# Eight merge gate columns: from the rounds of a tile to the stretch behind them

**Profile.** How to read it: one execution, slowest core, us unless ns; L and a number is a source line. 1 busy time by engine, 2 the same in 40 slices (tenths; PEclk the granted TensorE clock), 3 DMA queues, 4 the chain that set the end, 5 groups by cost and what they waited for, 6 DMA issues and landing times.

```text
span 1919.0 us, 26569 instructions; the slowest of 8 cores (1911.4 to 1919.0 us)
## 1 busy us (share of the span) xinstructions
PE 1492.3 (78%) x8548; PEld 775.6 (40%) x8682; DVE 1334.9 (70%) x1971; ACT 1123.5 (59%) x2066; POOL 224.8 (12%) x258
## 2 busy tenths in 40 slices
PE   2647574564787969998879799886979998787997
PEld 2223232232343447754335444443444444334543
DVE  1477777767579657838895695779649766975792
ACT  2578787786377545525883663478446536773551
POOL 4022221212022100000211000022100001210000
PEclk9878778776799989999989899999989999899999
DMA  9999999598621332444215244421423651225242
GB/s 242 177 136 106 137 99 137 75 153 172 214 88 67 120 122 96 171 174 132 88 66 176 88 175 177 155 89 65 139 103 137 214 181 39 88 88 198 91 174 88
DMA packets 81821, 251.27 MB, mean 131 GB/s; under 512 B 5650, under 2 KB 52114, under 8 KB 60308
## 3 DMA queue, kind: packets, MB, share of 16 engines
q1 hardware_dynamic: 33844, 210.73, 31.9%
q0 software_dynamic: 47840, 38.83, 18.9%
HBM read 274.74 MB, written 47.19 MB: 168 GB/s over the span
## 4 chain that ended last, share of the span: by engine, by line
PE 51%; issue 17%; DVE 16%; ACT 12%; DMA 2%; POOL 1%; DVEq 0%; ACTq 0%; SPq 0%; another core or an unknown queue 0%; POOLq 0%
PE ps_pair L360 18%; PE ps_pair L676 13%; PE ps_pair L788 8%; DVE s_gen L1246 6%; ACT s_gen L819 5%; PE ps_pair L440 3%; PE ps_pair L673 2%; DVE s_gen L1243 2%; ACT s_junk L819 2%; DVE s_ssm_state L1243 2%; DVE s_x_tok L1246 2%; PE ps_pair L554 1%; ACT L819 1%; DMA s_rowb<-rowb 1%; DVE s_h_tok L1246 1%
## 5 line engine op out<-in xcount | busy, mean ns | idle before, releaser
L1246 DVE SCALAR_TENSOR_TENSOR s_gen<-ps_pair,s_cvec,s_gen 128x509 f32<-128x509 f32 (+2 forms) x720 | 486.7, 744 | 63.7 <-ACT s_edge L819 61.2
L360 PE MATMUL ps_pair<-s_hT,s_slot 128*128 128x512 bf16 (+1 forms) x1613 | 396.1, 405 | 85.9 <-DVE s_gen L1246 56.2
L819 ACT ACTIVATE s_gen<-ps_pair,s_cvec 128x512 f32<-128x512 f32 x304 | 219.6, 774 | 193.7 <-PE ps_pair L676 88.3
L360 PEld LDWEIGHTS ps_pair<-s_hT,s_slot 128*128 128x128 bf16 x1664 | 168.2, 104 | 304.3 <-issue 143.7
L676 PE MATMUL ps_pair<-s_hT,s_slot 128*128 128x512 bf16 (+1 forms) x1275 | 252.9, 358 | 1.1
L676 PEld LDWEIGHTS ps_pair<-s_hT,s_slot 128*128 128x128 bf16 x1296 | 127.5, 98 | 125.4
L788 PE MATMUL ps_pair<-s_slot,s_regA 128*128 128x512 bf16 x749 | 168.1, 379 | 7.0 <-DVE s_gen L1246 5.0
L360 PE MATMUL ps_pair<-s_regB,s_slot 128*128 128x512 bf16 (+2 forms) x570 | 126.1, 370 | 21.9 <-DVE s_dtv L1243 10.5
L819 ACT ACT_TABLE_LOAD x91 | 116.8, 1283 | 41.3 <-DVE s_gen L1246 13.0
L819 ACT ACTIVATE s_junk<-ps_pair 128x512 bf16<-128x512 f32 (+2 forms) x49 | 36.4, 743 | 172.0 <-PE ps_pair L554 89.5
L819 ACT ACTIVATE s_gen<-s_gen,s_cst 128x512 f32<-128x512 f32 x192 | 136.0, 773 | 0.4
(11 more groups left out here) (190 smaller groups left out, 2204.5 us busy)
## 6 DMA issues: line engine op xcount, KB each, us to landing
s_slot<-wscr SPq DMA_DIRECT2D x160, 1024.0 KB, 6.7
s_x_tok<-x SPq DMA_DIRECT2D x36, 512.0 KB, 9.1
wscr<-w_up POOLq DMA_DIRECT2D x12, 1024.0 KB, 45.5
out<-s_x_tok SPq DMA_DIRECT2D x16, 512.0 KB, 4.0
wscr<-w_down POOLq DMA_DIRECT2D x6, 1024.0 KB, 67.6
s_gen<-x SPq DMA_DIRECT2D x12, 512.0 KB, 6.9
s_slot<-w_in POOLq DMA_DIRECT2D x4, 1024.0 KB, 50.5
wscr<-s_slot SPq DMA_DIRECT2D x4, 1024.0 KB, 12.5
```

Source lines behind the costliest of these rows:

```text
L360: mm = pe.do.matmul(out, w[:, kc, co:co + 128], act_T[:, kc, cs], start=(kc == 0), stop=(kc == 7))
L819: return act.do.activation(out=out, in_=in_, func=func, **kw)
L1246: return dve.do.scalar_tensor_tensor(out=out, in0=a, scalar=s, in1=b, op0=op0, op1=op1)
```

**Old kernel.**

- median of 3 runs: 1920.85 us (1919.64 to 1921.99)
- profiled execution, slowest core: 1920.95 us
- its span in the trace: 1919.0 us
- TensorE busy: 1492.3 us (78%)
- VectorE busy: 1334.9 us (70%)
- ScalarE busy: 1123.5 us (59%)
- last tile, 1678.00 to 1694.00 us: VectorE, ScalarE, TensorE busy: 15.68, 13.17, 9.96 of 16.00 us
- last tile, 1694.00 to 1705.10 us: VectorE, ScalarE, TensorE busy, granted clock: 9.12, 7.56, 9.45 of 11.10 us, 0.77
- last tile, 1717.10 to 1748.30 us: TensorE busy, granted clock: 31.04 of 31.20 us, 1.00

**Task.**

```
h = RMSNorm_pre(x)
u = h @ W_in      # [ssd z | ssd x,B,C | ssd dt | lru gate branch ly | lru x branch lx | merge gates g]
y_a = SSD mixer(z, xBC, dt)                   # chunked scan, gated norm
y_b = gelu(ly) * RG_LRU(conv4(lx))
m   = sigmoid(g_a) * (y_a @ P_a) + sigmoid(g_b) * (y_b @ P_b)
x   = x + RMSNorm_post(m @ W_out)
x   = x + RMSNorm_post2(GeGLU(conv3(RMSNorm_pre2(x) @ W_up)) @ W_down)
```

**Change tried.** On TensorE columns 0 to 3 leave the rounds and stand in a row behind the last round's state product, ahead of columns 4 to 7; they use bank pairs 0, 1, 0, 1. On ScalarE the tanh of columns 0 to 3 moves behind the last round's norm, ahead of columns 4 and 5. The two weight groups are named later, so that they are loaded later. The work itself stays the same.

```diff
@@ own_tile of TensorE
             front(ti, 0)
             yk, yw = weights(ti, "ly", 0)
             ly_pair(ti, 0, yw, 1)
-            gk, gw = weights(ti, "mg", 0)
-            gates(ti, 0, gw, 0)
             y_off(ti, 0)
...
                 front(ti, r + 1)
-                if r == 1:
-                    gk, gw = weights(ti, "mg", 1)
-                gates(ti, r + 1, gw, 0)
-                tally.same(("w_free", gk), ("mg", ti, r + 1))
                 y_off(ti, r + 1)
...
             state_in(ti, 3)
+            for m in range(4):
+                if m % 2 == 0:
+                    gk, gw = weights(ti, "mg", m // 2)
+                gates(ti, m, gw, m % 2)
+                tally.same(("w_free", gk), ("mg", ti, m))
             k2, w2 = weights(ti, "mg", 2)
             gates(ti, 4, w2, 0)
             gates(ti, 5, w2, 1)
@@ own_tile of ScalarE
             ly_out(ti, 0)
-            gates_out(ti, 0)
             lru_gates(ti, 0)
...
                     ly_out(ti, r + 1)
-                    gates_out(ti, r + 1)
                     y_T_out(ti, r)
                     lru_gates(ti, r + 1)
-            gates_out(ti, 4)
-            gates_out(ti, 5)
+            for m in range(6):
+                gates_out(ti, m)
             y_T_out(ti, 3)
             gates_out(ti, 6)
             gates_out(ti, 7)
```

**After the run.** Run time went up by 2.2%.

Moving four of the eight gate columns makes the kernel slower. It took 1962.56 and 1964.74 us, against 1920.85 us before; the ratio is 1.0223, with a 95% interval of 1.0193 to 1.0253. All times and ratios here leave out executions in which one die ran at a visibly lower clock than the other, which is why only two stand for the changed kernel.

A forecast was written before the change was run, and what follows sets the result against it. VectorE was taken to bound the rounds, TensorE the stretch behind: about 8.5 us per tile back against 17.3 lost, up to 2.3 more by clock; net 8.8 to 11.1, 35 to 44 over four tiles: 1961 us, range 1944 to 1973.

The forecast's parts named there:

- the 8.5 us per tile of the forecast: Rounds of an own tile: total won back by taking four gate columns out, about 8.5 us per tile.
- Ahead of the first round some 3 us come back: Before the first round: half of the 6.89 us TensorE block is a gate column; removing it returns some 3 us.
- In the three later rounds VectorE wins back no more than its wait: Three later rounds: a column costs TensorE 5.8 us, but VectorE regains at most 2 us each, less in the first.
- Behind the rounds four columns are 13.8 us of TensorE: Behind the rounds: four more columns at 3.45 us each add 13.8 us on TensorE, which had 0.95 us idle left.
- A new wait of 4.3 us: Behind the rounds: column 2 needs bank pair 0 again, which ScalarE empties late; TensorE idles 4.3 us.
- up to 2.3 us more through the clock: Behind the rounds: if the 4.3 us of idle lower TensorE's clock, up to 2.3 us more per tile.
- The other side: Later rounds: each column's whole 5.8 us on the chain, 17.4 and 3.5 us back against 17.3 lost; faster: 0.04.

**Why the prediction was right.**

The forecast was 1961 us, within 1944 to 1973; measured were 1962.6 to 1964.7. The main cause stands as forecast: the four gate columns left rounds in which VectorE sets the pace and TensorE had time to spare, and went to a stretch in which TensorE sets the pace. Leaving the rounds gave back 8 us per tile (32.6 us over four tiles); behind them they cost 18.4 us per tile (73.4 us over four tiles), 13.3 us of it as mere work and 5.1 us by a wait that the new order makes. With the columns cut to an eighth at their old places the kernel got 36 us faster, about 9 us per tile, and that is nearly all that moving them can win; with the changed order freed of its wait the four columns still cost 13.3 us per tile behind the rounds, and the kernel stayed 0.7% slower than before. That the gain in the rounds came so close to the 8.5 us per tile of the forecast is in part luck, as the second point shows.

Step by step:

- *Ahead of the first round some 3 us come back.* Measured 2.5 us: from the start of the rounds to VectorE's first LRU product it is 10.05 us in place of 12.60. With that one column alone taken away there, and one more put behind the rounds, the rounds got 10.0 us shorter over four tiles, and the time stayed within 0.2% of before. A column ahead of the first round is not hidden, so moving it is a draw.
- *In the three later rounds VectorE wins back no more than its wait, 2 us each and less in the first, some 5.5 us.* The waits went as forecast, but they were worth 4.3 us in the last tile. They had been 0.97, 1.84 and 1.98 us for TensorE's state product, and are 0.17 us each after the change. VectorE's rows of the first two, before:

```profile
1646.03 1.29 DVE L1243 TENSOR_TENSOR s_ybuf<-ps_pair,s_exb 128x512 f32<-128x512 f32 x2 [0.97 <-PE ps_pair L501]
...
1673.07 1.29 DVE L1243 TENSOR_TENSOR s_ybuf<-ps_pair,s_exb 128x512 f32<-128x512 f32 x2 [1.84 <-PE ps_pair L501]
```

  Between the starts of VectorE's first LRU product of each round the last tile's rounds got 0.9, 1.7 and 3.3 us shorter. The first two are the waits; the third is its wait of 1.8 us and 1.5 us that was not forecast, a collision with GpSimd that no longer takes place there (last section). Some 0.6 us are lost again at the end of the last round, where the stretch behind begins 0.68 us after VectorE's LRU product and not 0.12. So the sum of the forecast came right because the collisions that went, by the estimate in the last section 2 to 2.5 us per tile, made up for what the waits and the first column fell short.
- *Behind the rounds four columns are 13.8 us of TensorE, less 0.95 us of idle time.* Right within 0.5 us: forecast 12.85 us more; with the moved columns in other bank pairs, so that none waits for a pair, the stretch took 28.58 us against 15.23 before, 13.35 us more.
- *A new wait of 4.3 us, and up to 2.3 us more through the clock.* Both are there, a little smaller: 3.43 us of idle time, since the first two columns took 7.3 us in place of 6.9 and ScalarE freed the first pair 0.5 us earlier than by the old times, and about 1.7 us in the lowered clock (five columns in the 18.98 us from 1740.21 to 1759.19, where five times 3.45 are 17.25). The other bank pairs took both away and gave 5.1 us per tile.
- *The other side: the whole 5.8 us of each column in a round on the chain, and 1906 us.* It did not come. Much of TensorE's time for a column was covered: with 18.3 of the four columns' 20.9 us on TensorE left out at their old places, a tile got only 9 us shorter.

The busy times of the page point the other way: TensorE is busy for 78% of the span, the most of all engines, and rounds with fewer matmuls look like a gain. Each stretch has its own pace setter.

**What to carry to other kernels.**

Before work is moved, ask of both places which engine sets the pace there: here matmuls that filled TensorE's idle time under VectorE cost about half of their length (9 of 18.3 us per tile), and the full length where TensorE runs without a break. Where a run of matmul groups is put in front of an engine that empties their banks late, count how many groups fit into free banks until it comes; here a third pair for the third column was worth 20 us in four tiles. And if a column must leave the rounds, one that stands ahead of them, where the chain waits for it, is the one to take: here it cost nothing that could be measured.

**What was not expected of the hardware.**

In the second and third rounds one VectorE step took either 1.3 or 4.7 us, depending on whether VectorE or GpSimd started first, about 0.2 us apart or less. It is a pair of products of two f32 operands in SBUF (the LRU's gate times its input); GpSimd has two products of bf16 operands in SBUF at about that time. In the changed kernel, last tile, VectorE's timeline in the second and third round, then GpSimd's:

```profile
1679.58 4.70 DVE L1243 SCALAR_TENSOR_TENSOR s_gen<-s_gen 128x512 f32<-128x512 f32 x2
...
1704.94 1.29 DVE L1243 SCALAR_TENSOR_TENSOR s_gen<-s_gen 128x512 f32<-128x512 f32 x2
```

```profile
1679.39 2.03 POOL L1698 TENSOR_TENSOR s_xsD<-s_regA,s_rowb 128x1024 bf16<-128x1024 bf16 x1 [6.08 <-PE ps_pair L512]
1681.38 2.35 POOL L1698 TENSOR_TENSOR s_xdt<-s_regA,s_dtv 128x1024 bf16<-128x1024 bf16 x1
```

```profile
1705.13 4.00 POOL L1698 TENSOR_TENSOR s_xsD<-s_regA,s_rowb 128x1024 bf16<-128x1024 bf16 x1 [6.46 <-PE ps_pair L512]
1709.09 1.89 POOL L1698 TENSOR_TENSOR s_xdt<-s_regA,s_dtv 128x1024 bf16<-128x1024 bf16 x1
```

Where GpSimd began 0.19 us ahead, VectorE's pair took 4.70 us and ended 0.55 us after GpSimd's second product. Where VectorE began 0.19 us ahead, its pair took 1.29 us, and GpSimd's first product took 4.00 us instead of 2.03. The Trainium skill's page "SBUF — State Buffer", section "SBUF: two separate sides", says that VectorE with two SBUF inputs and a GpSimd operation that reads SBUF share one port pair as an exclusive lock, and that whoever starts first has it while the other blocks. These rows agree.

VectorE sets the pace in the rounds, so the first case costs more. In the changed kernel the time from the second round's pair to the third's was 25.36 us in three tiles, with 4.70 us for the pair, and 23.35 us in the remaining one, with 1.29 us: 2.0 us, and not the whole 3.4, because after the short pair VectorE loses some of it again. In the third round above, a later VectorE product of two SBUF operands took 1.95 us, where its like in the second round took 1.22, and then VectorE waited 1.07 us for TensorE.

Of the eight pairs in the second and third rounds of four tiles, all eight took 4.70 us in the kernel before and with one column fewer ahead of the rounds, three in the changed kernel, and one with renamed bank pairs and with the columns cut. At the 1.5 to 2.0 us measured for one, an estimate from these rows, the five that went make 8 to 10 of the 32.6 us by which the change shortened the rounds, and the seven that went 11 to 14 of the 36.0 us with the columns cut.

The collision also accounts for the shorter rounds of the kernel with renamed bank pairs. In its last tile the second round's pair began ahead of GpSimd; VectorE's row, then GpSimd's:

```profile
1658.61 1.29 DVE L1243 SCALAR_TENSOR_TENSOR s_gen<-s_gen 128x512 f32<-128x512 f32 x2
```

```profile
1658.80 4.00 POOL L1698 TENSOR_TENSOR s_xsD<-s_regA,s_rowb 128x1024 bf16<-128x1024 bf16 x1 [6.45 <-PE ps_pair L512]
```

GpSimd is released by TensorE's last product of the chunk. TensorE's row of that product, in the kernel with renamed pairs and then in the changed kernel:

```profile
1658.02 0.63 PE L512 MATMUL ps_pair<-s_xdt,s_MT 128*128 128x64 bf16 x8
```

```profile
1678.84 0.40 PE L512 MATMUL ps_pair<-s_xdt,s_MT 128*128 128x64 bf16 x8
```

In the changed kernel the clock had just risen there (granted 0.58 in the 3.8 us up to GpSimd's start); with renamed pairs it had not (0.50). The product then began 0.15 us later against VectorE's pair and took 0.63 us in place of 0.40, so that GpSimd came 0.38 us later and VectorE went first; in each of the last two tiles, where the pair took 1.29 us in place of 4.70, the rounds got 2.0 us shorter (83.41 in place of 85.38 and 85.36 us). So, by these rows, a slower TensorE made a faster round. That the state of the clock decides who is first is read from these rows; no run forced the order of the two engines.
